# Four parts of the second layer's modulation: summed by VectorE in the first layer's merge, in place of TensorE products in its attention

### Which function is being tuned?

```
for l in range(DEPTH):                         # DEPTH = 2
    need_ctx = l < DEPTH - 1
    mod   = silu_c  @ w_ada[l] + b_ada[l]      # latent stream
    mod_c = silu_cc @ w_ada[l] + b_ada[l]      # context stream
    sh1, sc1, g1, sh2, sc2, g2 = split(mod, 6)
    h_lat = rmsnorm(x_lat, norm1_g[l]) * (1 + sc1) + sh1      # h_ctx in the same way
    y_lat, y_ctx = token_mixers(h_lat, h_ctx, ...)            # attention, merge, out product
    x_lat = x_lat + g1 * y_lat
    h_lat = rmsnorm(x_lat, norm2_g[l]) * (1 + sc2) + sh2
    x_lat = x_lat + g2 * grouped_moe(h_lat, ...)
    if need_ctx: ...                           # the same for x_ctx, first layer only
return rmsnorm(x_lat, final_norm_g)
```

### What was edited?

The second layer gives up 16 of its 24 ada chunks as PE products: parts 2 to 5. Their weights are laid out by depth instead of width (`_over_depth`): a "col" chunk holds all 1024 columns of a part for two blocks of 128 rows. Four such chunks make a part. DVE multiplies each block by the latent stream's silu column and adds it to `acc` (`column_sum`, two instructions a chunk). PE then sums over the partitions, which also turns the row into columns (`turn_columns`: eight products with a block of `acc` as stationary tile and one column of ones), and DVE adds the bias (`column_mod`). The col chunks stand in `stream` between the merge chunks; each merge group sums a part, which is turned in the next group behind its first gate chunk, the last one in the first out chunk. The turned sums take results of the bank rotation in groups 1 to 3 (one each), and bank 6 for the last. The attention keeps 12 pairs, at every even item. The second layer's `shw` and `shift` and its second-norm coefficients are made for the latent stream alone.

```diff
+        acc = place("acc", [P, 2, D], F32, A0 + 64 * K1)
...
             for j in range(N_MERGE):
-                gate, lead = results(6, chunk=True), results(2, chunk=True)
+                gate = results(2, chunk=True)
+                if l == 0 and j > 0:
+                    s["col"] += results(1)
+                gate += results(4, chunk=True)
+                lead = results(2, chunk=True)
                 c0, c1 = results(1, chunk=True) + results(1), results(2, chunk=True)
                 s["merge"].append({"gate": gate, "br": [[lead[0]] + c0, [lead[1]] + c1]})
+            if l == 0:
+                s["col"] += results(1, [6])
...
-        rest = [(0, c) for c in range(8, N_ADA)] + [(1, c) for c in range(N_ADA)]
+        rest = [(0, c) for c in range(8, N_ADA)] + [(1, c) for c in range(8)]
...
-        pair_at = {(0, i): m for i, m in zip([0, 1, 2, 3, 4, 5, 6, 7, 9, 10, 11, 12, 14, 15, 16, 17, 19, 20, 21, 22],
-                                             range(n_early, len(pairs)))}
+        pair_at = {(0, i): m for i, m in zip([0, 2, 4, 6, 8, 10, 12, 14, 16, 18, 20, 22], range(n_early, len(pairs)))}
+        col_at = {(j, a): [4 * j + n for n in ((0,), (1, 2), (3,))[a]] for j in range(N_MERGE) for a in range(3)}
...
-            stream += [("mix", s) for s in range(n_split + N_IN + N_UP, n_end)]
+            late = [("mix", s) for s in range(n_split + N_IN + N_UP, n_end)]
+            if l == 0:
+                for j in range(N_MERGE - 1, -1, -1):
+                    for a in (2, 1, 0):
+                        late[4 * j + a + 3:4 * j + a + 3] = [("col", n) for n in col_at[j, a]]
+            stream += late
...
+                    elif kind == "col":
+                        sp.wait_ge(col_step, 2 * n + 2)
...
+            def column_sum(n):
+
+                p = at_col[n]
+                part, first_kb = n // 4, n % 4 * 2
+                to = acc[:, (part + 1) % 2, :]
+                dve.wait_ge(*raw_wait(p))
+                for a in range(2):
+                    kb = first_kb + a
+                    by = cs[:, 8 + N_COND * kb:9 + N_COND * kb]
+                    src = raw[:, ring_slot[p], a * D:(a + 1) * D]
+                    if kb == 0:
+                        ins = nc.vector.tensor_scalar(to, src, by, None, ALU.mult)
+                    else:
+                        dve.wait_ge(col_step, KB * part + kb)
+                        ins = nc.vector.scalar_tensor_tensor(out=to, in0=src, scalar=by, in1=to, op0=ALU.mult, op1=ALU.add)
+                    ins.then_inc(col_step, 1)
...
+            def column_mod(part):
+
+                b, was = plan[0]["col"][part]
+                dve.wait_ge(full[b], nth(b, was))
+                o = KB * (part + 2)
+                nc.vector.tensor_tensor(mod[:, 1, o:o + KB, 0], bank[b][:, 0:KB], vec[:, V_LAYER + V_BADA + o:V_LAYER + V_BADA + o + KB],
+                                        ALU.add).then_inc(free[b], 1)
...
                     for a in range(3):
                         low(s + 2)
+                        if l == 0 and a == 1 and j > 0:
+                            column_mod(j - 1)
+                        if l == 0:
+                            for n in col_at[j, a]:
+                                column_sum(n)
                         s += 1
...
-                for st in range(2):
+                for st in range(ns):
...
+            def turn_columns(part):
+
+                b, was = plan[0]["col"][part]
+                claim((b, was))
+                pe.wait_ge(col_step, KB * (part + 1))
+                for m in range(KB):
+                    ins = nc.tensor.matmul(bank[b][:, m:m + 1], acc[:, (part + 1) % 2, m * P:(m + 1) * P], ones[:, 0:1],
+                                           start=True, stop=True)
+                ins.then_inc(full[b], 1)
...
                         feature_major(s, M["gate"][2 * a:2 * a + 2], nq)
+                        if l == 0 and j > 0 and a == 0:
+                            turn_columns(j - 1)
                         s += 1
...
                         ins.then_inc(w_used, 1)
+                        if l == 0 and a == 0 and j == 0:
+                            turn_columns(N_MERGE - 1)
```

More of the change, by code:

```diff
@@ L194, in build @@
         ada_mod = sem("ada_mod")
+        col_step = sem("col_step")
         cst_in = [sem(f"cst_in{l}") for l in range(DEPTH)]
@@ L325, in build @@
                           else [i + 2, i + 3] if its[i + 2][1] % 2 == 0 else [] for i in range(len(its))]
-            s["merge"] = []
+            s["merge"], s["col"] = [], []
             for j in range(N_MERGE):
-                gate, lead = results(6, chunk=True), results(2, chunk=True)
+                gate = results(2, chunk=True)
[3 more added lines that the diff above has]
+                lead = results(2, chunk=True)
                 c0, c1 = results(1, chunk=True) + results(1), results(2, chunk=True)
                 s["merge"].append({"gate": gate, "br": [[lead[0]] + c0, [lead[1]] + c1]})
+            if l == 0:
+                s["col"] += results(1, [6])
             s["shift"] = results(1, [6])[0]
@@ L394, in build @@
         at_ada = {n: p for p, (kind, n) in enumerate(stream) if kind == "ada"}
+        at_col = {n: p for p, (kind, n) in enumerate(stream) if kind == "col"}
         at_mix = {n: p for p, (kind, n) in enumerate(stream) if kind == "mix"}
@@ L469, in _ @@
                     load(p, wts[l * N_ADA + c])
+                elif kind == "col":
+                    load(p, wts[N_ADA + 8 + n])
                 elif isinstance(home[n], int):
@@ L1039, in coefficients @@
                 dve.wait_ge(ada_mod, k1 // 2 if (l, which) == (0, 0) else ada_upto[0 if which == 0 else l])
+                n = 1 if (l, which) == (1, 1) else 2
+                if n == 1:
+                    b, was = plan[0]["col"][2]
+                    dve.wait_ge(free[b], was + 1)
                 link(nc.vector.scalar_tensor_tensor(
-                    out=coef[:, l, which, k0:k1, :], in0=mod[:, l, 24 * which + 8 + k0:24 * which + 8 + k1, :], scalar=1.0,
-                    in1=vec[:, o + k0:o + k1].rearrange("p (k s) -> p k s", s=1).to_broadcast([P, k1 - k0, 2]),
+                    out=coef[:, l, which, k0:k1, 0:n], in0=mod[:, l, 24 * which + 8 + k0:24 * which + 8 + k1, 0:n], scalar=1.0,
+                    in1=vec[:, o + k0:o + k1].rearrange("p (k s) -> p k s", s=1).to_broadcast([P, k1 - k0, n]),
                     op0=ALU.add, op1=ALU.mult))
@@ L1265, in _ @@
                         mod[:, l, 24:32, st:st + 1].to_broadcast([P, KB, N_EXP]), ALU.mult))
-                nc.vector.tensor_reduce(shift[:], shw[:].rearrange("p s k e -> p s e k"), AX, ALU.add).then_inc(shw_done, 1)
+                nc.vector.tensor_reduce(shift[:, 0:ns], shw[:, 0:ns].rearrange("p s k e -> p s e k"), AX, ALU.add)\
+                  .then_inc(shw_done, 1)
                 n_norm = 2 * l + 1
@@ L1274, in _ @@
                         low(s + 2)
+                    if l == 0 and j == 0:
+                        column_mod(N_MERGE - 1)
                     for c in range(2):
@@ L1296, in _ @@
                         dve.wait_ge(full[b], nth(b, was))
-                        nc.vector.tensor_copy(shift[:], bank[b][:, 0:2 * N_EXP].rearrange("p (s e) -> p s e", e=N_EXP))\
+                        nc.vector.tensor_copy(shift[:, 0:ns], bank[b][:, 0:ns * N_EXP].rearrange("p (s e) -> p s e", e=N_EXP))\
                           .then_inc(free[b], 1)
@@ L1961, in _ @@
                             pe.wait_ge(shw_done, l + 1)
-                            nc.tensor.matmul(bank[b][:, 0:2 * N_EXP], ones[:], shift[:].rearrange("p s e -> p (s e)"),
+                            nc.tensor.matmul(bank[b][:, 0:ns * N_EXP], ones[:], shift[:, 0:ns].rearrange("p s e -> p (s e)"),
                                              start=True, stop=True).then_inc(full[b], 1)
@@ L2195, in _over_rows, with _over_depth @@
     return w.reshape(2, 4, P, 512).transpose(0, 2, 1, 3).reshape(2, P, CH)
+def _over_depth(w):
+    n = w.shape[1] // D
+    return w.reshape(4, 2, P, n, D).transpose(3, 0, 2, 1, 4).reshape(4 * n, P, CH)
 def _chunks(i):
-    got = [_over_width(i["w_ada"][l]) for l in range(DEPTH)]
+    got = [_over_width(i["w_ada"][0]), _over_width(i["w_ada"][1][:, 0:2 * D]), _over_depth(i["w_ada"][1][:, 2 * D:])]
     for l in range(DEPTH):
```

### What does the profiler show before the change?

One profiled execution on the slowest core, in us unless ns is written; L12 is line 12 of the kernel. 1 busy time (PEld: TensorE's weight loads), 2 busy tenths in 40 slices (PEclk: granted clock), 3 DMA queues, 4 the chain that ended last, 5 costly groups with the idle time before them and its releaser, 6 DMA issues.

```text
span 1281.9 us, 17771 instructions
## 1 busy us (share of the span) xinstructions
PE 1230.9 (96%) x6762; PEld 979.5 (76%) x6762; DVE 858.5 (67%) x1338; ACT 693.2 (54%) x1043; POOL 14.9 (1%) x28
## 2 busy tenths in 40 slices
PE   6999999999999999999999999999799998999997
PEld 4787555688888886788888887886499986888875
DVE  4654555433443637499998897757755667899986
ACT  4433545522233334488886784445654455788863
POOL 0100000000000000000000000100000000000000
PEclk8999999999999999999999999999999998999998
DMA  9621799722222210399998894332045541899981
GB/s 366 267 99 66 297 398 371 288 95 96 99 99 99 99 66 1 118 368 370 369 365 324 323 368 151 136 124 74 1 137 193 182 148 66 319 371 366 368 308 40
DMA packets 38563, 268.98 MB, mean 210 GB/s; under 512 B 4240, under 2 KB 5392, under 8 KB 6480
## 3 DMA queue, kind: packets, MB, share of 16 engines
q1 hardware_dynamic: 37520, 263.39, 55.4%
q0 software_dynamic: 960, 4.46, 0.9%
HBM read 266.78 MB, written 1.05 MB: 209 GB/s over the span
## 4 chain that ended last, share of the span: by engine, by line
PE 88%; DVE 6%; ACT 2%; DMA 2%; issue 1%; SPq 0%; DVEq 0%; ACTq 0%; PEldq 0%
PE bank L1562 22%; PE bank L1564 22%; PE bank L1563 22%; PE bank L2036 3%; PE bank L1649 3%; PE bank L1829 3%; PE bank L1872 2%; DMA raw<-weights 2%; PE bank L1854 2%; DVE lo L925 2%; PE bank L1923 1%; PE bank L2131 1%; PE bank L2132 1%; PE bank L2101 1%; PE bank L1764 1%
## 5 line engine op out<-in xcount | busy, mean ns | idle before, releaser
L925 DVE TENSOR_TENSOR lo<-raw,w_hi 128x1024 fp32r<-128x1024 f32 x400 | 486.7, 1232 | 211.3 <-ACT w_hi L545 207.0
L545 ACT CAST w_hi<-raw 128x1024 fp32r<-128x1024 f32 x400 | 418.2, 1051 | 265.3 <-PE bank L1564 259.1
L1562 PE MATMUL bank<-h_hi,w_hi 128*128 128x512 f32 (+1 forms) x512 | 177.7, 347 | 4.2 <-DVE h_lo L985 2.1
L1563 PE MATMUL bank<-h_lo,w_hi 128*128 128x512 f32 (+1 forms) x512 | 176.2, 344 | 0.0
L1564 PE MATMUL bank<-h_hi,lo 128*128 128x512 f32 (+1 forms) x512 | 176.2, 344 | 0.0
L1562 PE MATMUL bank<-w_hi,h_hi 128*128 128x512 f32 (+1 forms) x320 | 127.2, 398 | 0.3 <-DVE h_lo L1412 0.2
L1564 PE MATMUL bank<-w_hi,h_lo 128*128 128x512 f32 (+1 forms) x320 | 124.6, 389 | 0.0
L1563 PE MATMUL bank<-lo,h_hi 128*128 128x512 f32 (+1 forms) x320 | 124.6, 389 | 0.0
L1562 PEld LDWEIGHTS bank<-h_hi,w_hi 128*128 128x128 f32 x512 | 97.4, 190 | 21.3 <-issue 5.5
L1564 PEld LDWEIGHTS bank<-h_hi,lo 128*128 128x128 f32 x512 | 97.3, 190 | 11.6
L1563 PEld LDWEIGHTS bank<-h_lo,w_hi 128*128 128x128 f32 x512 | 97.4, 190 | 11.0
(11 more groups left out here) (262 smaller groups left out, 1993.1 us busy)
## 6 DMA issues: line engine op xcount, KB each, us to landing
raw<-weights SPq DMA_DIRECT2D x248, 1024.0 KB, 5.0
x<-tokens SPq DMA_DIRECT2D x4, 512.0 KB, 5.4
nab<-na_bias POOLq DMA_DIRECT2D x2, 1024.0 KB, 8.7
rp<-rope POOLq DMA_DIRECT2D x2, 512.0 KB, 4.3
ft<-dft POOLq DMA_DIRECT2D x2, 512.0 KB, 4.7
out<-x SPq DMA_DIRECT2D x4, 256.0 KB, 2.2
fd<-dft POOLq DMA_DIRECT2D x2, 128.0 KB, 5.5
vec<-vectors SPq DMA_DIRECT2D x1, 176.0 KB, 2.4
```

The costliest lines, as they stand in the source:

```text
L545: nc.scalar.copy(w_hi[:, g % N_HI, :], raw[:, ring_slot[c], o:o + HALF]).then_inc(hi_done, 1)
L925: nc.vector.tensor_tensor(lo[:, ring_slot[c], o:o + HALF], raw[:, ring_slot[c], o:o + HALF], w_hi[:, g % N_HI, :].bitcast(F32), ALU.subtra ...
L1562: nc.tensor.matmul(o, l_hi, r_hi, start=start, stop=False)
L1563: nc.tensor.matmul(o, l_hi, r_lo, start=False, stop=False)
```

### What were the times without the change?

| | us |
|---|---|
| median of 3 runs (lowest, highest) | 1287.53 (1283.13, 1289.34) |
| the profiled execution | 1283.59 |
| its span | 1281.9 |

### Did it help?

The kernel now needs 0.79% more time.

| | before | changed |
|---|---|---|
| median of 8 runs, us | 1283.26 (1280.61 to 1289.34) | 1295.66 (1290.63 to 1297.68) |
| span of the profiled execution | 1281.9 | 1293.7 |
| ratio to before | | 1.0079, 95% interval 1.0055 to 1.0104 |

By the ratio the changed kernel is some 10 us slower (0.0079 of 1283.3 is 10.1, by the interval 7.1 to 13.3); the two medians lie 12.4 apart. The forecast was +8.2 us and 1294.

What follows compares the result with a forecast made beforehand. The prediction took PE to bound the kernel, with 88% of the chain that ended last. Its terms, -12.1 + 7.6 + 11.0 + 2.0 - 0.3 = +8.2 us, on the four executions' mean of 1285.9 gave 1294, range 1283 to 1301.

Steps and rivals of the forecast that it cites:

- Attention, -12.1: First layer's attention: eight pairs and two turnings fewer, less new waits of PE; -12.1 us.
- item-20 wait of 0.5: Attention, item 20: half the scores claim banks of item 21 that a late bias add holds; 0.5 us.
- Turned sums, +7.6: Merge and out product: four sums of eight small PE products, 1.9 us each with nothing covering them; +7.6 us.
- Column sums, 0: Merge: DVE's sixteen column sums fit in its free time; 0, bound 2.6 us if one stands ahead of a late step.
- Pause, +11.0: Out product's start: PE waits for bank 1, freed by gated(1,1), late behind the load of m17; +11.0 us.
- Clock behind the pause, +2.0: Out product after the pause: PE's clock is low following the idleness; +2.0 us, bounds 0 and 4.
- Second layer, -0.3: Second layer's out product: its shifted banks remove today's 0.34 us wait; -0.3 us.
- One sign: New profile: PE idle about 11 us after the last branch chunk, put down to a multiplication on DVE.
- No pause: Rival, out product: m17 in time or bank free, only the wait for `m_lo` stays; +0.1 us, 1286; chance 0.17.
- Paced by loads: Rival: loads paced the attention, the chain's whole 8.82 us goes, and no pause; -7.6 us, 1278; chance 0.13.
- Thin ring in each group: Rival, merge: loads landing in 8.5 us stall PE in each group, out pause 14.5; +16.5 us, 1302; chance 0.15.

Runs made afterwards that it cites:

- e4: Kernel before with the attention's part of the change alone, the second layer's parts 2 to 5 zeros; 1273.23 us, ratio 0.9922.
- e5: e3 with the 12 attention pairs at items 0, 1, 3, 5 and on to 21 instead of the even items; 1273.48 us, ratio 0.9915.
- e2: Changed kernel with chunk s+2 split after the multiplications in the first layer, on DVE and ACT; 1288.01 us, ratio 1.0039.
- e7: Kernel before with only the bank rotation moved by one in groups 1 to 3 of the first layer's merge; 1286.72 us, ratio 1.0015.
- e1: Changed kernel, but the turned sums of groups 1 to 3 take a bank without moving the rotation; 1289.06 us, ratio 1.0044.
- e3: Changed kernel with both edits: rotation left as before (e1) and chunk s+2 split after the multiplications (e2); 1280.87 us, ratio 0.9973.
- e6: e3 with seven of the eight products of each turned sum left out; 1277.52 us, ratio 0.9948.
- e8: e3, but with the split of chunk s+2 after the multiplications in the last merge group alone; 1279.50 us, ratio 0.9953.

### Why was the prediction right?

The direction, the size and the mechanism held: +8.2 forecast, +10 measured. That the forecast 1294 lies within 2 us of the measured 1295.66 is in part luck: its base of 1285.9 was 2.6 above the median of before, and the sum was too low. By its steps, from the stage table:

- **Attention, -12.1:** 12.35 at full clock (e4), 10.97 in the changed kernel. Its new idle times were 8.45 against 8.8. The item-20 wait of 0.5 didn't come, the turning at item 15 took 1.04 in place of 0.70.
- **Turned sums, +7.6:** 5.35 for three (merge of e5, at full clock, less before) and 1.80 for the last, together 7.15.
- **Column sums, 0:** DVE's new work of 28 x 1.284 + 4 x 0.746 us cost PE nothing in the merge. It added nothing to the 10.77 either, since DVE then waited 4.99 for m17. In e2, where that wait is gone, it stands ahead of `gated(0,0)` with 2.60, which is the bound that I had given ("2.6 once should one stand ahead of a late step").
- **Pause, +11.0:** 10.77. I had DVE's low half of m17 end 7.6 behind m15; it was 7.3. The end of gated(1,1) I had at 11.0; it was 10.7.
- **Clock behind the pause, +2.0:** 2.55.
- **Second layer, -0.3:** the out product's first record there has no idle time in the three kernels with the shifted rotation (changed, e2, e7), and 0.34 in the seven others.

One sign failed: I had said that the pause would be put down to a multiplication on DVE, and the profile put it down to "issue".

What I missed is a term of the same kind in another place: the clock. The bare attention fell to the low level twice, about 1.4 us in the attention (97.38 against e4's 96.00) and 1.6 at the merge's start (e4's 176.45 against 174.84). With 3.0 added, 0.45 off the turned sums, 0.23 off the pause and 0.55 on the clock term, my sum is 11.1, beside the stages' 11.3. In e5, where the pairs fill the waits, neither shows. That the waits cause the fall fits all kernels here (no fall in before, e5 and e7; one or two in all with even items), but it is not shown: no run held the waits and changed nothing else, and with the same waits e2 and e4 kept the clock near 199, where the changed kernel, e1, e3, e6 and e8 lost it. The waits alone don't decide it.

The rivals. *No pause*: false, 10.77. *Paced by loads*: false by e4, -12.35 in the stage and no more. *Thin ring in each group*: PE waits for no weights in the merge, and ACT could start on m17 5.0 us behind m15 with two more loads issued directly behind it; its claim that they share the engines to m17's harm isn't borne out. In the trace m17, m18 and m19 are issued at 415.22, 415.59 and 416.07 and land one after the other, at 420.18, 422.64 and 425.11; m17 took 4.96, and 4.93 before, when it was issued alone. The Trainium skill (DMA: Bandwidth & Descriptors, "Queues, rings and completion order") has descriptors taken in ring order; the trace agrees with that, with these numbers. In e1 I repeated a mistake that the prediction hadn't needed to face: I traced one claim and not the one behind it.

### What carries over to other kernels?

Where banks or slots are handed out by a fixed count, one more result moves every later owner: write down who frees the bank of each following claim, up to the next fixed assignment, and when. A ring that also serves a second stream is shorter for the first; look not only at whether its consumer is in time, but at what an in-order engine has behind the wait for it. And work taken out of a busy stage should leave its filler where the waits are: moving twelve pairs was worth more (7 us, e5 against e3) than the whole exchange without it (3.5, e3 against before).

### What did the runs show of the hardware?

A wait of PE on a bank was put down to "issue" in three kernels with the pause at the same matmul (10.77, 4.64, 0.83), and to the DVE line in e1 (5.14): a long "issue" is not proof that nothing was waited for. PE needn't stand still for long to lose its clock: in the changed kernel it fell twice with no wait over 1.20 us in the attention, and the loss was 1.4 and 1.6 us. The Trainium skill (TensorE: Matmul & The Clock Gate, "HAM oscillation — how this bites in real kernels") tells of a wait of some 3 to 5 us for a load behind each group of products, after which the next group starts at the low level. The pause of 10.77 us agrees: the granted clock was 0.50 behind it. The two falls in the attention and at the merge's start show that no single wait of that length is needed.
